# Two chunks in one product for the level steps of a recurrence's heads, with the filler dealt out anew

## The diff under test

The late half of each even chunk's tile gets the queries of the odd chunk beside it, and the other way round. One product of the even with the odd tile then has one chunk's level above its diagonal and the other's, turned, below it, so a level from 1 to 7 takes two products. The masks of the levels cover both sides of the diagonal, `gather` copies half as many elements into a new tile `hpair`, zeroed once at the start, and after level 7 the part above the diagonal goes straight into the chunks of one parity of `hattn`, and that below it through two transposes (`pair_turn`) into the others. `nearest` has three products in place of two. The filler of the first three heads is three k-tiles in each of the steps 0 to 7 and two in each of 8 to 11, in place of 3, 3, 2 in turn; its sum, 32, is the same.

```diff
@@ -127,6 +127,7 @@
         else:
             h = 1 << (level - 1)
             m = (r[:, None] // (2 * h) == r[None, :] // (2 * h)) & (r[:, None] % (2 * h) < h) & (r[None, :] % (2 * h) >= h)
+            m = m | m.T
         c[:, COFF["lev"] + level * P:COFF["lev"] + (level + 1) * P] = m
     c[:, COFF["eps"]:COFF["eps"] + 3] = [[EPS, LN_EPS, EPS * EPS]]
 
@@ -145,7 +146,7 @@
 
 
 STEPS = 12
-FILLS = [[3, 3, 2] * 4, [3, 3, 2] * 4, [3, 3, 2] * 4, [4] * 8 + [0] * 4]
+FILLS = [[3] * 8 + [2] * 4, [3] * 8 + [2] * 4, [3] * 8 + [2] * 4, [4] * 8 + [0] * 4]
 MEM_LEAD = {9: 2, 10: 4, 11: 8}
 MEM_FILLS = [9, 10] * 6
 FV_TURN = [5, 5, 5, 5]
@@ -270,6 +271,7 @@
         mem_sq = [hkk[:, n * NMEM:(n + 1) * NMEM] for n in range(6)] + [hqq[:, n * NMEM:(n + 1) * NMEM] for n in (4, 5)]
         hE, hZ, hattn = carve(early, at, 2, S), carve(early, at, 3, S), carve(early, at, S)
         hkt, hS = carve(early, at, 3, P), carve(early, at, 3, P)
+        hpair = carve(early, at, 2 * P)
 
         at = [r1]
         memk = carve(arena, at, KT * NMEM)
@@ -505,13 +507,20 @@
                     if t == 0:
                         pe.wait_ge(sem("hg_kq"), 1)
                     a, b = hkk[:, t * S:(t + 1) * S], hqq[:, t * S:(t + 1) * S]
+                    for c in range(TT):
+                        last = mm(w[:, c * P:(c + 1) * P], a[:, c * P:(c + 1) * P], b[:, c * P:(c + 1) * P],
+                                  start=True, stop=True)
                 else:
                     pe.wait_ge(sem("h_z"), 7 * t + l)
-                    a = b = hZ[:, l % 2, :]
-                for c in range(TT):
-                    last = mm(w[:, c * P:(c + 1) * P], a[:, c * P:(c + 1) * P], b[:, c * P:(c + 1) * P],
-                              start=True, stop=True)
+                    z = blocks(hZ[:, l % 2, :])
+                    for p in range(2):
+                        last = mm(w[:, p * P:(p + 1) * P], z[:, 2 * p, :], z[:, 2 * p + 1, :], start=True, stop=True)
                 last.then_inc(wk_done[2 + l % 2], 1)
+
+            def pair_turn(t):
+
+                pe.wait_ge(sem("h_pair"), t + 1)
+                turn_tile(("pt", t), 2, hpair, 2)
 
             def head_states(t):
 
@@ -601,6 +610,7 @@
                         pe.wait_ge(sem("h_qk"), t + 1)
                         turn_tile(("kt", t), 2, hZ[:, 0, :], 3)
                     elif s == 9:
+                        pair_turn(t)
                         head_states(t)
                     elif s == 10:
                         head_out(t)
@@ -1654,15 +1664,21 @@
 
             def gather(t, l):
                 ps = wait_full(dve, ("level", t, l))
-                mask = C("lev", l).rearrange("p (a b) -> p a b", a=1).broadcast_to([P, TT, P])
+                mask = C("lev", l).rearrange("p (a b) -> p a b", a=1)
                 if l == 0:
                     if t:
                         dve.wait_ge(wk_done[2], uses[("ho", t - 1)][1] + 1)
-                    free(TTop(blocks(hattn), blocks(ps[:, :]), mask, ALU.mult), ("level", t, l))
+                    free(TTop(blocks(hattn), blocks(ps[:, :]), mask.broadcast_to([P, TT, P]), ALU.mult), ("level", t, l))
                 else:
-                    free(nc.vector.copy_predicated(blocks(hattn), mask.bitcast(I32), blocks(ps[:, :])),
-                         ("level", t, l))
-                dve.drain()
+                    free(nc.vector.copy_predicated(blocks(hpair), mask.broadcast_to([P, 2, P]).bitcast(I32),
+                                                   blocks(ps[:, 0:2 * P])), ("level", t, l))
+                dve.drain()
+
+            def above_diagonal(t, odd, src):
+
+                into = hattn.rearrange("p (a o b) -> p a o b", a=2, o=2)[:, :, odd, :]
+                mask = C("neg").rearrange("p (a b) -> p a b", a=1).broadcast_to([P, 2, P])
+                return nc.vector.copy_predicated(into, mask.bitcast(I32), blocks(src))
 
             def one_plus(rows, e, one_e, exp_done, one):
 
@@ -1707,12 +1723,16 @@
                 def halves(a, k):
                     return a.rearrange("p (n c) -> p n c", c=2 * half)[:, :, k * half:(k + 1) * half]
 
+                def later(a, odd):
+                    return a.rearrange("p (a o n c) -> p a o n c", a=2, o=2, c=2 * half)[:, :, odd, :, half:]
+
                 dve.wait_ge(sem("h_e"), 7 * t + l)
                 if l == 2 and t:
                     wait_read(dve, ("kt", t - 1))
                 e, z = hE[:, l % 2, :], hZ[:, l % 2, :]
                 TTop(halves(z, 0), halves(tile(hkk, t), 0), halves(e, 0), ALU.mult)
-                TTop(halves(z, 1), halves(tile(hqq, t), 1), halves(e, 1), ALU.mult)
+                for odd in range(2):
+                    TTop(later(z, 1 - odd), later(tile(hqq, t), odd), later(e, odd), ALU.mult)
                 dve.drain().then_inc(sem("h_z"), 1)
 
             def fox_logits(p, i):
@@ -1761,6 +1781,8 @@
                 j = AT["hgrn"] + n
                 name, t = STREAM[j]
                 ps = taken(j)
+                if n == 0:
+                    nc.vector.memset(hpair, 0.0)
                 if name == "ff":
                     leave(TTop(fneg[0:FH, :], ps[0:FH, :], rstd[0:FH, :], ALU.mult), j)
                     dve.drain()
@@ -1828,10 +1850,12 @@
                 if t == HG - 1:
                     fox_normalise(t - 1, 2)
                 gather(t, LEVELS - 1)
+                dve.drain().then_inc(sem("h_pair"), 1)
 
                 dve.wait_ge(sem("h_eb"), 2 * t + 2)
                 TTop(hZ[:, 2, :], tile(hqq, t), hE[:, 1, :], ALU.mult)
                 copy(s_eb, hE[:, 1, P - 1::P])
+                above_diagonal(t, 0, hpair)
                 dve.drain()
                 if 0 < t < HG - 1:
                     fox_normalise(t - 1, 2)
@@ -1841,6 +1865,8 @@
                     sub_direct(AT["mem"])
                     for n in range(2):
                         mem_low(n)
+                ps = wait_full(dve, ("pt", t))
+                free(above_diagonal(t, 1, ps[:, 0:2 * P]), ("pt", t))
                 ps = wait_full(dve, ("hs", t))
                 copy(hS[:, 0, :], ps[:, 0:P])
                 dve.drain()
```

## What the kernel has to compute

```python
def hgrn2_chunkwise(q, f_logit, i, lb):
    f = lbh + (1.0 - lbh) * jax.nn.sigmoid(heads(f_logit, HGRN_KEY_DIM))
    kk = 1.0 - f
    g = jnp.log(f)
    qq = jax.nn.silu(heads(q, HGRN_KEY_DIM))
    ...
    def step(state, inp):
        qc, kc, ic, gc = inp
        bcum = jnp.cumsum(gc, axis=2)
        diff = bcum[:, :, :, None, :] - bcum[:, :, None, :, :]
        decay = jnp.exp(jnp.where(causal[:, :, None], diff, -jnp.inf))
        attn = jnp.einsum('bhtd,bhsd,bhtsd->bhts', qc, kc, decay)
        intra = jnp.einsum('bhts,bhsv->bhtv', attn, ic)
        inter = jnp.einsum('bhtd,bhdv->bhtv', qc * jnp.exp(bcum), state)
        ...
```

## Baseline

| | |
|---|---|
| time, median of 3 | 1946.58 us (1944.97 to 1946.78) |
| profiled execution, its own time | 1946.08 us |
| its span | 1944.3 us |
| TensorE busy | 1898.3 us (98%), 9382 instructions |
| VectorE busy | 1014.5 us (52%), 1637 instructions |
| ScalarE busy | 1084.4 us (56%) |
| DMA | 339.99 MB, mean 175 GB/s |
| chain that ended last | TensorE 81%, VectorE 10%, ScalarE 2%, DMA 2% |

### One profiled run, no edit

The page is one execution under the profiler, slowest core; times in us unless marked ns, Lnnn a source line. Parts: engine busy times, 40 slices in busy tenths (PEclk is TensorE's granted clock), DMA queues, the critical chain, the costliest instruction groups (busy, mean ns, idle before and its releaser), DMA issues.

```text
span 1944.3 us, 26271 instructions
## 1 busy us (share of the span) xinstructions
PE 1898.3 (98%) x9382; PEld 1561.9 (80%) x9382; DVE 1014.5 (52%) x1637; ACT 1084.4 (56%) x1512; POOL 255.4 (13%) x299
## 2 busy tenths in 40 slices
PE   7999989999999999999989999999999989999998
PEld 6877778877888888878878888888788878888886
DVE  5466664435513232458888877688632273133134
ACT  7555566534433333454578997688574554344343
POOL 0100001110111111111111111111111101111110
PEclk9999999999999999999999999999999989999999
DMA  7854458853888889869877768877979839998884
GB/s 226 191 120 111 129 143 204 184 119 91 201 192 195 192 194 193 193 134 211 178 170 185 175 161 212 199 180 169 221 171 197 188 88 215 194 191 194 193 180 112
DMA packets 94346, 339.99 MB, mean 175 GB/s; under 512 B 10488, under 2 KB 10488, under 8 KB 93984
## 3 DMA queue, kind: packets, MB, share of 16 engines
q0 software_dynamic: 42480, 153.64, 43.7%
q1 hardware_dynamic: 47232, 169.14, 30.3%
q10 hardware_dynamic: 4528, 15.81, 2.3%
HBM read 334.27 MB, written 4.28 MB: 174 GB/s over the span
## 4 chain that ended last, share of the span: by engine, by line
PE 81%; DVE 10%; ACT 2%; DMA 2%; DVEq 2%; issue 2%; ACTq 1%; SPq 0%
PE bank L384 21%; PE bank L386 20%; PE bank L385 20%; DVE ssum L2042 5%; PE bank L495 2%; PE bank L497 2%; PE bank L496 2%; DMA wl<-in_weights 1%; PE work L512 1%; PE work L464 1%; PE bank L399 1%; PE bank L401 1%; PE bank L400 1%; DVE xt L2076 1%; PE work L762 1%
## 5 line engine op out<-in xcount | busy, mean ns | idle before, releaser
L958 ACT ACTIVATE wh<-raw 128x1024 fp32r<-128x1024 f32 x295 | 312.2, 1058 | 600.7 <-PE bank L386 535.0
L384 PE MATMUL bank<-XAh,wh 128*128 128x512 f32 x1392 | 549.2, 395 | 11.8 <-DVE XAl L1571 9.2
L386 PE MATMUL bank<-XAh,wl 128*128 128x512 f32 x1392 | 543.1, 390 | 0.0
L385 PE MATMUL bank<-XAl,wh 128*128 128x512 f32 x1392 | 542.7, 390 | 0.0
L938 POOL DMA_DIRECT2D wl<-in_weights x295 | 255.2, 865 | 1659.0 <-ACT wl L959 1622.6
L384 PEld LDWEIGHTS bank<-XAh,wh 128*128 128x128 f32 x1392 | 262.0, 188 | 69.7 <-issue 13.2
L959 ACT ACTIVATE wl<-raw 128x1024 fp32r<-128x1024 f32 x295 | 307.7, 1043 | 0.0
L386 PEld LDWEIGHTS bank<-XAh,wl 128*128 128x128 f32 x1392 | 261.9, 188 | 55.4
L385 PEld LDWEIGHTS bank<-XAl,wh 128*128 128x128 f32 x1392 | 262.1, 188 | 53.8 <-issue 0.7
L384 PE MATMUL bank<-XBh,wh 128*128 128x512 f32 x720 | 282.2, 392 | 0.4 <-DVE wl L1518 0.4
L385 PE MATMUL bank<-XBl,wh 128*128 128x512 f32 x720 | 280.6, 390 | 0.0
(11 more groups left out here) (354 smaller groups left out, 2130.4 us busy)
## 6 DMA issues: line engine op xcount, KB each, us to landing
raw<-in_weights SPq DMA_DIRECT2D x294, 512.0 KB, 6.4
wl<-in_weights POOLq DMA_DIRECT2D x287, 512.0 KB, 7.9
arena<-scratch ACTq DMA_DIRECT2D x20, 512.0 KB, 5.3
wraw<-in_weights SPq DMA_DIRECT2D x12, 512.0 KB, 7.3
raw<-in_weights SPq DMA_DIRECT2D x8, 384.0 KB, 3.6
wl<-in_weights POOLq DMA_DIRECT2D x8, 384.0 KB, 6.1
h<-in_xT SPq DMA_DIRECT2D x4, 512.0 KB, 7.4
spill<-cst ACTq DMA_DIRECT2D x8, 256.0 KB, 5.6
```

The lines of the kernel that those rows point to most:

```text
L384: mm(bank[s][:, 0:w], hi, tile(X[0], k, w), start=(n == 0), stop=False)
L385: mm(bank[s][:, 0:w], hi, tile(X[1], k, w), start=False, stop=False)
L386: last = mm(bank[s][:, 0:w], lo, tile(X[0], k, w), start=False, stop=(n == len(kts) - 1))
L958: act_(wh[j % 4][:, :], raw[a % 2][:, :], ACT.Copy)
```

## Forecast, written ahead of the run

The prediction took TensorE to bound the head stage: 12.2 us off for products, less 1.3 for transposes and 2.4 lost to waits, is 8.5 us saved, giving 1938.1 us, range 1934.5 to 1942.5.

## Measured

The edit hardly moved the run time (-0.48%).

| | before | after |
|---|---|---|
| time, median of 6 | 1946.68 us (1944.97 to 1951.79) | 1937.92 us (1933.10 to 1938.62) |
| ratio, 95% interval | | 0.9952 (0.9942 to 0.9962) |
| profiled execution, its own time and span | 1946.08, 1944.3 us | 1937.81, 1935.9 us |
| TensorE busy, instructions | 1898.3 us, 9382 | 1890.2 us, 9278 |
| VectorE busy, instructions | 1014.5 us, 1637 | 1011.7 us, 1674 |

The kernel is 8.76 us faster. In the two traces the whole of it lies in the four heads. From the first head's level 0 to the last head's column sums the kernel before took 167.63 us (86.32 to 253.95) and the changed one 158.77 us (86.93 to 245.70), 8.86 us less. The part ahead of it came out 0.61 us longer, and the part behind it 0.15 us shorter. The last head's column sums stand at 253.95 us in the trace before, so the heads reach further than to about 243 us.

What follows compares the result with a forecast made beforehand.

Steps and rivals of the forecast that it cites:

- lost to waits: Steps after the second and third score blocks: about 0.8 to 1 us a head in three heads, 2.4 us not saved.
- TensorE's products: Levels 1 to 7 of four heads: 28 steps of 0.87 us each lose half, 0.435 us, 12.2 us off.
- the steps behind the FoX score blocks: After the second and third blocks most of the saving is lost, 0.8 to 1 us a head in three heads.
- little slack: Level 2 after nearest, with the FoX head's logits: TensorE reaches it 0.435 us sooner; nearest has three instructions for two.
- The wait ahead of the third turn: Turn ending the third score block: already waits 0.25 us for the normalisation; VectorE gets another predicated copy, its gather shrinks.
- The transposes: Eight transposes added on TensorE over the heads, at 17.6/112 = 0.157 us each, cost 1.3 us.
- the step that failed: Filler in the heads: its total is unchanged in every head, so moving it is worth only the waits it hides.
- The other side: VectorE's chain sets every level step: none of 12.2 us gained, some 3 us added, 1949.5 us; chance of slower 0.03.

## Afterwards

### Why the prediction was right, and where its terms were off

The prediction was 1938.1 us, in a range of 1934.5 to 1942.5; measured were 1937.92 us against 1946.68 us. The sum was close, but it stands on terms that missed in both directions, and that they met is in part luck. It put 2.4 us down as lost to waits. With the filler in its old places 4.4 us were lost (11.4 us due, 6.99 us gained in the heads); the new places, for which it had no term, won 1.87 us back and left 2.5.

- **The main cause: TensorE's products.** The prediction took TensorE as the bound of the head stage and counted 28 levels (seven in each of the four heads, with two products in place of four) at 0.435 us, 12.2 us. A level took 0.87 us before and 0.42 after. With only the products put back (four per level again, all else of the change kept), a level took 0.86 us, the heads 167.49 us in place of 158.77, and the kernel 1945.57 us against 1945.38 us of the kernel before, ratio 1.0002 (0.9991 to 1.0012). So the gain is the 56 products, and all else that was changed comes to 0.14 us without them (167.49 against 167.63 us before): the halved gather is not the gain. But 56 products, priced alone at 0.22 us, brought 8.72 us, 0.156 us each. Of the 3.6 us missing, 2.0 us shows as idle time of TensorE (2.69 us in the heads with the products put back, 4.68 us in the changed kernel); the other 1.6 us shows nowhere as a wait, but a record is longer than a matmul's step and can cover one.
- **Where it was lost.** The prediction placed the loss in the steps behind the FoX score blocks, 0.8 to 1 us a head in three heads. That is where most of it was: in the third head 0.18, 0.35 and 0.62 us behind the first, second and third blocks. Behind the first, where it saw little slack, the product started 0.51 us after VectorE's last input before and 0.18 us after it now, so there was 0.33 us to give of the 0.44 us. Another 0.34 us was lost over the turn of the fourth block, which the prediction did not name, and this belongs to the filler's new places: they take 0.69 us of work from that step, and alone, in the kernel before, they shortened it only from 6.84 to 6.48 us. By head it missed. Against 2.86 us due to each (seven levels at 0.44 less 0.22 for the transposes), the second head lost 1.03 us, the third 1.35, the last 0.48, and the first, put down as losing nothing, gained 0.28 more than due (the new places of the filler alone took 0.22 us off it, 34.23 to 34.01).
- **The wait ahead of the third turn,** the transposes of the third FoX score block on TensorE. The prediction saw the wait of 0.25 us for VectorE's normalisation, and another copy ahead of it beside a shorter gather. The step from level 7 to that turn did not become 0.44 us shorter but 0.18 us longer, and the wait grew to 0.88 us: VectorE's chain from the block's logits to the end of the normalisation took 4.94 us before (190.07 to 195.01) and 5.11 us after (184.86 to 189.97). Moving that one copy (0.45 us) behind the normalisation cut the wait to 0.51 us; moving a product and a small copy too removed it and made the second and third heads 1.11 us shorter each. VectorE's order set the turn, so TensorE's faster level 7 bought nothing there: from level 7 to the states' products behind the turn it is 6.27 us with two products, and 6.26 us with the four put back.
- **The transposes** were priced at 1.3 us, from the mean of a group of transposes. In the trace two take 0.22 us, and without them (half of the chunks then hold a wrong matrix) the first three heads were 0.21 to 0.25 us shorter: 0.9 us for four heads.
- **The filler was the step that failed.** The filler is the k-tiles of the FoX projections between the steps. The prediction said that moving it is worth only what waits it hides and gave it no term. With the old places in the changed kernel the heads took 160.64 us, so the new places are worth 1.87 us there; in the kernel before they were worth only 0.67 us. The shorter levels make TensorE come early to level 3 (a wait of 0.65 us with the old places), and the third k-tile fills that time. In 0.46 us of the 1.87, all in the first head, no wait shows, and its cause stays open.
- **The sum in numbers.** Predicted: 12.2 - 1.3 - 2.4 = 8.5 us. Measured: 28 x 0.44 = 12.3 us of products, less 0.9 us of transposes, leaves 11.4 us; the heads gained 8.86 us, so 2.5 us were lost net of what the filler gave. The other side, VectorE's chain setting every level, did not come: between score blocks a level's step fell by the full 0.44 us (4.47 to 4.02 us from level 3 to 4).

### What to carry to other kernels

When work is taken from the engine that bounds a stage, price it step by step: it counts in full only until the next engine's chain arrives last, and here a wait of 0.25 us in the trace before marked the place where a saving of 0.44 us was refused. Then filler and the order of the other engine's instructions are the same change's second half: the filler's places were worth 0.67 us before and 1.87 us after, and one product and two copies moved behind the instruction that is waited for gave 2.2 us more in the heads.

### What the runs showed that was not expected

Single executions differ by more than these terms, and the difference lies outside the stage that was changed. The part behind the heads, the same code in every kernel, took 1690.35 us in the profiled execution before (1944.3 - 253.95), 1690.2 in the changed kernel, 1693.87 in the one without transposes and 1686.73 in the one with the normalisation ahead of the product and both copies (1929.3 - 242.57). So the 1931.11 us of that last kernel's one execution is not all its heads' 2.19 us. What sets that part was not tried. In the thirteen timings of the kernel before that were taken beside the kernel with the products put back, the mean granted clock goes by and large with the time: four at 0.995 took 1943.03 to 1944.90 us, five at 0.993 took 1944.03 to 1949.44 us, a tie that shows no cause. Half a microsecond in the heads has to be read from the heads.

Inside the heads, too, the clock can fall, as the kernel without transposes shows. Behind a wait of TensorE for ScalarE its granted clock fell to 0.50, which is 1.2 GHz, for a stretch of the last head, and the four score matmuls took 2.08 us:

```profile
238.60:241.40 2.80, 2.80 (x9) 1.20 (x9) 0.86 (x3) 2.80 (x5) 0.00 (x0) 0.50 0.02 6
241.40:245.00 3.60, 3.24 (x28) 3.05 (x26) 3.29 (x10) 2.78 (x6) 0.86 (x1) 1.00 0.70 170
```

```profile
236.29 0.88 PE L587 MATMUL work<-arena 128*64 128x128 f32 x12 [1.39 <-ACT arena L1096]
238.70 2.08 PE L569 MATMUL work<-arena 64*128 64x512 f32 x4
```

In the changed kernel the same wait was 1.22 us, the clock stayed at 1.00, and the matmuls took 1.13 us:

```profile
238.35 0.88 PE L587 MATMUL work<-arena 128*64 128x128 f32 x12 [1.22 <-ACT arena L1097]
...
240.47 1.13 PE L569 MATMUL work<-arena 64*128 64x512 f32 x4
```

The Trainium skill, in "TensorE: Matmul & The Clock Gate", section "What's actually happening", says that the gate has two states, half rate and full, set by how busy the array has lately been; the rows agree, with 0.50 and 1.00 in neighbouring stretches and an idle stretch ahead of the fall. The step from the states to the outputs, in which the fall lies, took 6.91 us against 5.35 in the changed kernel, 1.56 us more, while leaving out the transposes saved 0.9 us in all. Why a wait of 1.39 us was followed by a fall and one of 1.22 us was not stays open.
